# Reads of activations and routes issued by ScalarE, and its rounding one tile earlier

## The edit

SyncE's queue in "down" holds tiles of v alone. ScalarE issues the reads of `act_in` and `g_cur` from its own queue (`load_columns`): half 0 of the first step before the stage's loop, half 1 of a step at its tile 0, half 0 of the next step at tile 4. ScalarE rounds the weighted activations of tile j+1 before it rounds v of tile j+2. The waits for the stores of the routes and activations move with the reads.

```diff
--- before.py
+++ after.py
@@ -633,16 +633,6 @@
 
                 def load_down(step, first=False):
                     for n, slot in enumerate(TILES["down"][1]):
-                        h = n // 4
-                        if n % 4 == 0:
-
-                            sp.wait_ge(a_lo_done.sem, a_lo_done.at("down", layer, step, n + 4 - DOWN))
-                            sp.dma_start(act_in[:, h].rearrange("p n t -> p (n t)"),
-                                         act_dram[:, ds(step * (DOWN * DENSE) + n * DENSE, 4 * DENSE)]
-                                         ).then_inc(act_loaded[h].sem, 16)
-                            sp.dma_start(g_cur[:, h], route_dram[:, :, ds(step * (DOWN * TOKENS) + n * TOKENS, 4 * TOKENS)]
-                                         ).then_inc(g_loaded[h].sem, 16)
-
                         if first and n < 4:
                             sp.wait_ge(col_lo.sem, col_lo.at("rest", layer, 0, COLUMNS["rest"] + n + 1 - 4))
                         else:
@@ -650,18 +640,9 @@
                         sp.dma_start(W[:, slot, :], tab_v[layer * KEYS + step * DOWN + n]).then_inc(tile_loaded[slot].sem, 16)
 
 
-                for b in range(2):
-                    sp.wait_ge(route_stored[b].sem, route_stored[b].at("route", layer, STEPS["route"] - 1, 48))
-                    sp.wait_ge(act_stored[b].sem, act_stored[b].at("rest", layer, 0, 0))
-                    sp.sem_inc(held, 1)
                 load_down(0, first=True)
-                with sp.Fori(1, 15) as step:
+                with sp.Fori(1, 16) as step:
                     load_down(step)
-
-                for b in range(2):
-                    sp.wait_ge(act_stored[b].sem, act_stored[b].at("rest", layer, 0, 64))
-                    sp.sem_inc(held, 1)
-                load_down(15)
 
                 sp.wait_ge(boundary, (layer + 1) * (nstage * 4) + 1)
                 sp.sem_inc(held, 1)
@@ -1356,18 +1337,44 @@
 
                     for b in range(2):
                         act.wait_ge(route_stored[b].sem, route_stored[b].at("route", layer, STEPS["route"] - 1, 48))
+                        act.wait_ge(act_stored[b].sem, act_stored[b].at("rest", layer, 0, 0))
                         act.sem_inc(held, 1)
 
-                    def splits(step, last=False):
+                    def load_columns(step, h):
+
+                        act.wait_ge(a_lo_done.sem, a_lo_done.at("down", layer, step, 4 * h + 4 - DOWN))
+                        act.dma_start(act_in[:, h].rearrange("p n t -> p (n t)"),
+                                      act_dram[:, ds(step * (DOWN * DENSE) + h * (4 * DENSE), 4 * DENSE)]
+                                      ).then_inc(act_loaded[h].sem, 16)
+                        act.dma_start(g_cur[:, h], route_dram[:, :, ds(step * (DOWN * TOKENS) + h * (4 * TOKENS), 4 * TOKENS)]
+                                      ).then_inc(g_loaded[h].sem, 16)
+
+                    load_columns(0, 0)
+
+                    def splits(step, last=False, stored=False):
                         for j in range(DOWN):
+                            if j + 1 < DOWN:
+                                round_weighted(step, j + 1)
+                            elif not last:
+                                round_weighted(step + 1, 0)
+                            if j == 0:
+                                load_columns(step, 1)
+                            if j == 4 and not last:
+                                if stored:
+                                    for b in range(2):
+                                        act.wait_ge(act_stored[b].sem, act_stored[b].at("rest", layer, 0, 64))
+                                        act.sem_inc(held, 1)
+                                load_columns(step + 1, 0)
                             if j + 2 < DOWN:
                                 lead_down(step, j + 2)
                             elif not last:
                                 lead_down(step + 1, j + 2 - DOWN)
-                            round_weighted(step, j)
-
-                    with act.Fori(0, STEPS["down"] - 1) as step:
+
+                    round_weighted(0, 0)
+
+                    with act.Fori(0, STEPS["down"] - 2) as step:
                         splits(step)
+                    splits(STEPS["down"] - 2, stored=True)
                     splits(STEPS["down"] - 1, last=True)
 
                     act.wait_ge(row_used.sem, row_used.at("summed", layer, STEPS["summed"] - 1, 8))
```

## The program it belongs to

```python
def peer_ffn(h, w_q, sub_keys, u_tab, v_tab):
    ...
        g = jax.nn.softmax(top_s, axis=-1).reshape(P_TOKEN_BLOCK, P_HEADS * P_TOPK)
        u = u_tab[experts]
        vv = v_tab[experts]
        a = jax.nn.gelu(jnp.einsum('td,ted->te', xb, u).astype(jnp.float32), approximate=False) * g
        return jnp.einsum('te,ted->td', a.astype(vv.dtype), vv)
```

## Where the time went without the edit

| | before |
|---|---|
| median of the runs | 4315.36 us |
| profiled execution, its own time | 4326.75 us |
| span of the profile | 4324.9 us |
| mean granted TensorE clock | 0.961 |
| PE busy | 3934.6 us (91%) |
| DVE busy | 2613.4 us (60%) |
| ACT busy | 1516.3 us (35%) |
| POOL busy | 1286.2 us (30%) |
| SyncE's queue: moved, share of 16 engines | 497.43 MB, 32.7% |
| ScalarE's queue: moved, share of 16 engines | 100.68 MB, 6.0% |
| first "down" stage in the profile, about | 1588 to 2120 us |

### Profiler output for the unedited kernel

The page is one execution under the profiler, slowest core; times in us unless marked ns, Lnnn a source line. Parts: engine busy times, 40 slices in busy tenths (PEclk is TensorE's granted clock), DMA queues, the critical chain, the costliest instruction groups (busy, mean ns, idle before and its releaser), DMA issues.

```text
span 4324.9 us, 60743 instructions
## 1 busy us (share of the span) xinstructions
PE 3934.6 (91%) x18070; PEld 2975.9 (69%) x18070; DVE 2613.4 (60%) x5090; ACT 1516.3 (35%) x2428; POOL 1286.2 (30%) x884
## 2 busy tenths in 40 slices
PE   4888999989999999999959889998999999999998
PEld 2434555389999987777724344653899999877776
DVE  2543323147899967777734432332479999577776
ACT  3334333133444433333332343332334444333332
POOL 0000000045876752222100000000458767422221
PEclk9998999999999999999979989999999999999999
DMA  4341112234789998899634311122347899999986
GB/s 172 122 146 47 54 53 84 84 120 147 251 293 359 384 361 315 326 329 334 224 133 146 122 47 56 51 95 73 127 152 258 300 360 385 360 324 325 325 325 218
DMA packets 340816, 906.66 MB, mean 210 GB/s; under 512 B 28689, under 2 KB 160017, under 8 KB 337169
## 3 DMA queue, kind: packets, MB, share of 16 engines
q1 hardware_dynamic: 215824, 497.43, 32.7%
q0 software_dynamic: 84480, 306.22, 18.8%
q10 hardware_dynamic: 40320, 100.68, 6.0%
HBM read 788.87 MB, written 115.34 MB: 209 GB/s over the span
## 4 chain that ended last, share of the span: by engine, by line
PE 46%; DVE 19%; DMA 15%; issue 13%; ACT 3%; POOL 2%; DVEq 1%; POOLq 0%; SPq 0%; ACTq 0%; PEldq 0%
DMA W<-tab_v 13%; PE bank L689 13%; PE bank L759 8%; PE bank L678 5%; PE bank L679 5%; PE bank L680 4%; DVE u_lo L1964 3%; DVE arena L1918 3%; PE bank L786 3%; PE bank L815 2%; DVE gathered_rows L1827 2%; PE bank L745 2%; DVE arena L1924 1%; POOL u_lo L1429 1%; DVE arena L1867 1%
## 5 line engine op out<-in xcount | busy, mean ns | idle before, releaser
L1429 POOL TENSOR_TENSOR u_lo<-W,u_hi 128x1024 fp32r<-128x1024 f32 x272 | 688.9, 2534 | 1054.5 <-ACT u_hi L1262 1050.0
L678 PE MATMUL bank<-h_hi,u_hi 128*128 128x384 f32 (+1 forms) x2176 | 759.4, 349 | 47.0 <-POOL u_lo L1429 47.0
L679 PE MATMUL bank<-h_lo,u_hi 128*128 128x384 f32 (+1 forms) x2176 | 739.6, 340 | 0.0
L680 PE MATMUL bank<-h_hi,u_lo 128*128 128x384 f32 (+1 forms) x2176 | 739.4, 340 | 0.0
L678 PE MATMUL bank<-u_hi,a_hi 128*128 128x512 f32 x1536 | 609.6, 397 | 65.3 <-DVE a_lo L1968 57.2
L680 PE MATMUL bank<-u_hi,a_lo 128*128 128x512 f32 x1536 | 604.3, 393 | 0.0
L679 PE MATMUL bank<-u_lo,a_hi 128*128 128x512 f32 x1536 | 604.1, 393 | 0.0
L1345 ACT ACTIVATE u_hi<-W 128x1024 fp32r<-128x1024 f32 x256 | 272.5, 1064 | 746.5 <-PE bank L680 385.2
L678 PEld LDWEIGHTS bank<-h_hi,u_hi 128*128 128x128 f32 x2176 | 413.1, 190 | 58.1 <-issue 36.2
L1437 POOL DMA_INDIRECT gathered_rows<-v_rows,arena x192 | 227.7, 1186 | 652.2 <-DVE banks4and L1943 636.4
L679 PEld LDWEIGHTS bank<-h_lo,u_hi 128*128 128x128 f32 x2176 | 413.2, 190 | 5.6
(11 more groups left out here) (193 smaller groups left out, 5906.6 us busy)
## 6 DMA issues: line engine op xcount, KB each, us to landing
W<-tab_u SPq DMA_DIRECT2D x256, 512.0 KB
W<-tab_v SPq DMA_DIRECT2D x256, 512.0 KB
W<-stream SPq DMA_DIRECT2D x206, 512.0 KB, 4.3
act_scratch<-act_out ACTq DMA_DIRECT2D x256, 192.0 KB
route_scratch<-arena ACTq DMA_DIRECT2D x24, 2048.0 KB
act_in<-act_scratch SPq DMA_DIRECT2D x64, 768.0 KB
g_cur<-route_scratch SPq DMA_DIRECT2D x64, 768.0 KB
gate_raw<-gate_tiles POOLq DMA_DIRECT2D x48, 512.0 KB, 3.8
```

The source lines that it names most:

```text
L678: mm(out, w[0], a[0], start=first, stop=False)
L679: mm(out, w[0], a[1], start=False, stop=False)
L680: return mm(out, w[1], a[0], start=False, stop=last)
L1429: nc.gpsimd.tensor_tensor(u_parts[1][:, b, :], raw, u_parts[0][:, b, :].bitcast(F32), ALU.subtract).then_inc(col_lo.sem, 1)
```

## On the chip

The edit cost 4.5% of the run time.

| | before | after |
|---|---|---|
| median of the runs | 4320.72 us (5 runs, 4310.04 to 4324.63) | 4511.74 us (5 runs, 4507.26 to 4515.52) |
| profiled execution, its own time | 4326.75 us | 4515.52 us |
| span of the profile | 4324.9 us | 4514.0 us |
| mean granted TensorE clock | 0.961 | 0.942 |
| PE busy | 3934.6 us | 4006.9 us |

The kernel before now has five runs, and its median is 4320.72 us instead of the 4315.36 us of its first three. The ratio is 1.0446, with a 95% interval of 1.0431 to 1.0461: the kernel became 4.5% slower. The two spans differ by 189.1 us, and PE shows all of it: 117.0 us more idle time ahead of the "down" matmuls (182.3 less 65.3) and 72.3 us more busy time (4006.9 less 3934.6), together 189.3 us.

What follows compares the result with a forecast made beforehand. The prediction took PE's "down" matmuls to be held up by late tiles of v, with bandwidth limiting the gain: 4315 - 72 (faster tiles) + 16 (later stage entries) = 4259 us, 8 in 10 between 4222 and 4305.

Steps and rivals of the forecast that it cites:

- What bounded the stage before: In the two "down" stages, PE loses about 0.37 us a tile, some 95 us over 256 tiles, to late v.
- Bandwidth limits what comes back: In "down", 1.44 MB a tile at 365 GB/s takes 3.95 us; 4.16 us a tile expected, 72 us less.
- way to a slower kernel: In "down", v, gathers and 512-byte route pieces share engines, lowering the transfer rate; slower by over 0.3%: 0.09.
- The price of the slower side: Late v or reads in "down": 4.50 us a tile, 13 us more, with 16 us of entry about 4344 us.
- The entry of the stage: At each "down" stage's start, ScalarE issues the first read after its last store: 2 x 8 = 16 us more.

## Afterwards

### Why the prediction was wrong

It was wrong in its direction: 4259 us was forecast, within 4222 to 4305, and 4511.74 us was measured.

**What bounded the stage before: right.** The prediction read a loss of 0.37 us a tile from ScalarE's wait for late tiles of v, which kept it from rounding the activations of the tile before. With ScalarE's new order alone, and the reads of activations and routes left in SyncE's queue, the kernel took 4238.11 us, 86 us less than before (ratio 0.9794), and PE was busy without a gap, 443 matmuls in 100 us. Nearly all of the 95 us of loss came back by the order alone; the move of the reads wasn't needed for it.

**"Bandwidth limits what comes back": this step failed.** The prediction divided the 1.44 MB of a tile by the rate at full share, found 3.95 us, just under PE's 4.08, and took 4.16 us a tile. A mean rate tells nothing of which transfer gets the engines. Activations and routes have two half buffers, so only one read is ahead of its use, and it has 12.1 us: four tiles at PE's pace, 16.3 us, less the 4.2 us from one landing to the next issue. In one queue with v, the read stood ahead of the tiles of v issued after it, and v, which has four slots, bore the delay. In a queue of its own it shared the engines with v and the gathers, was used 16.7 us after its issue, and four tiles took 20.9 us, 5.21 us a tile. **The main cause of the measured slowdown is that the reads of activations and routes, moved to ScalarE's queue, no longer go ahead of v and take 16.7 us where 12.1 are allowed.** The move alone, with the old order, took 4468.02 us (ratio 1.0335), 144 us more than before. With the reads still in ScalarE's queue but v held back until each had landed, a read took 9.9 us and the kernel 4317.96 us, the time of before.

**Why the read is the one that loses: missed.** The routes come in pieces of 512 bytes, v in much longer ones. The prediction named the short pieces only in its way to a slower kernel, as a lower total rate. What fell most was the read's part: while the routes were under way beside v and the gathers, they got 0.54 MB of 3.51 MB. With the same bytes of the read all in 6 KB pieces, in the same queues and order, the read took 9.7 us and the kernel 4255.71 us. So the queue of its own cost this much only together with the short pieces. That run read its long pieces from another place in DRAM, and the place was not tried by itself.

**The price of the slower side: mis-sized.** It was put at 4.50 us a tile, 4344 us with the entry. In the first stage 5.21 us a tile were measured. The prediction had no loop in it, in which each late read makes the next one late, and no price for the clock inside the stage: after the pauses of about 3 us that were looked at, one for each read, it was granted at half, and PE's busy time rose by 72.3 us beside 117.0 us of idle time.

**The entry of the stage: right.** Two times 8 us were forecast, since ScalarE issues the first read only after its last store. The read was issued at 1583.42 and not at 1562.80, and the stage's matmuls began 6.7 us later in the first layer and 9.0 us in the second, measured from the end of the first "down" stage: 15.7 us. The kernel with the long pieces and the kernel with the new order alone both run the stage at the pace of the matmuls; they differ by 17.6 us in their times, and the matmuls began 8.8 and 10.0 us later where ScalarE issues the reads.

The sum as it came out, from the first to the last matmul of each stage: 655.1 us instead of 565.1, and 648.5 instead of 565.1, 173.4 us more in the two stages; with the 15.7 us of the entries that is 189.1 us, the difference of the spans.

### What to carry to other kernels

A transfer moved to a queue of its own isn't given bandwidth, it gives up its place. Before it is moved, ask for each transfer how far ahead of its use it can be issued, and how long its pieces are beside those of the others: here the one that had two half buffers and 512-byte pieces belonged ahead of the one that had four slots, and one queue in the right order did that for nothing. Where a buffer is refilled only after its last use, add the transfer's time to the time from landing to the next issue and compare it with the time of the work that it feeds; a mean rate below the limit doesn't show this loop. And where a change has two parts, price each by itself: here the order was worth 86 us less and the queue 144 us more. The two don't add up: together they cost 191 us. Once the read paces the stage, the order has nothing to win, and it lets 4.2 us pass from a landing to the next issue where the old order lets 3.5.

### What the runs showed of the hardware that was not expected

- A read that runs beside transfers of other queues got fewer bytes when part of it was in short pieces: the same bytes took 16.7 us with half of them in pieces of 512 bytes, and 9.7 us with all in pieces of 6 KB (from another place in DRAM, which was not tried by itself). In 9.5 us of the former the queue with the 512-byte pieces moved 1064 packets and 0.54 MB, and the two others 396 and 425 packets and 1.43 and 1.55 MB.
- 512-byte pieces did not keep the engines from 383 GB/s (mean of 13 us) as long as longer pieces of other queues were mixed in. Low rates were seen at the start of a read, before a piece of the routes had moved: 201 and 154 GB/s in two windows of 1 us in the kernel after, 209 and 246 GB/s in the kernel before. The kernel with the long pieces did not show this at the read that was looked at (418 and 381 GB/s); what causes it is open.
- The stage can run its matmuls without a gap at a busy share of the DMA engines of 0.99 and 351 GB/s, so a nearly full DMA system by itself cost PE nothing. The prediction had left 0.08 us a tile for it.
